# One hybrid decoder layer on 8 cores: new orders for TensorE, ScalarE, VectorE and the weight tiles

## Chip, cores and metric

The kernel runs on 8 cores of one Trainium2 chip, in two dies (cores 0 to 3 and 4 to 7). The time is that of the slowest core, in device microseconds. All cores run the same program on their own tokens; none sends data to another.

## The reference

One layer of a decoder with two groups of attention heads, for 512 tokens of width 1024, in float32:

```python
u = rmsnorm(h, g_mix)
mq, mk, mv, dq, dk, dv, z = split(u @ w_in)          # w_in: 1024 x 4096 columns
m_out = moba_attention(mq, mk, mv)                   # 8 heads of 64; at 512 tokens: causal attention
d_out = diff_attention(dq, dk, dv)                   # 4 heads: softmax(1) - lam * softmax(2), then rmsnorm
y = concat([m_out, d_out]) * silu(z)
h = h + y @ w_out
gate = sigmoid(rmsnorm(h, g_ple) @ w_ple_gate)
h = h + gate * (p @ w_ple)
return rmsnorm(h, g_final)
```

The first 16 of the 64 elements of each query and key are rotated by position (rope). MoBA selects up to three blocks of 256 keys; 512 tokens have two, so every earlier block is selected.

## The kernel before

**Split.** Each core owns 64 of the 512 tokens, which its copy of x lists first. It computes keys and values of all 512 tokens, and queries, gates and everything behind them for its own 64. The weights therefore pass through every core: 50 tiles of 128 x 1024 numbers (512 KB each), in the order of the list `ORDER` (from which `LOADS`, line 46, is made). `k02` is the third tile of the first keys projection. `USES` is the order in which TensorE is done with them; a semaphore that counts used tiles frees the slots by it.

**Two parts of every number.** TensorE multiplies rounded operands. To keep float32 accuracy, ScalarE rounds every operand (the high part, `..._hi`), VectorE subtracts that from the original (the low part, `..._lo`, `..._rest`), and TensorE adds three products: high by high, high by low, low by high. A weight tile thus passes through a landing slot (`raw`, 4 slots), ScalarE (`weights_hi`, line 680) and VectorE (`weights_lo`, line 1033) before TensorE can use it. Nine such split tiles fit in `ring`.

**The head.** x comes in nine pieces: piece 0 and piece 1 are the two halves of x's first 128 rows, and each of pieces 2 to 8 is a further 128 rows. `x_hi(i)` (line 864) and `x_lo(i)` (line 1274) split them. The first two weight tiles come in two halves: `first_hi(k)`, `first_lo(k)` (lines 854, 1264) split the halves of tile 0, `second_hi(k)`, `second_lo(k)` (lines 859, 1269) those of tile 1. SP's queue carries, in this order: x pieces 0 to 2, the first half of tile 1, piece 3, its second half, pieces 4 to 6, tile 2, pieces 7 and 8, small constants, tile 3, the rope table, and then tiles 4 onwards. ScalarE's queue carries both halves of tile 0. The load of tile 4 waits for `first_lo(1)`, that of tile 5 for `second_lo(1)`, that of each later tile j for `weights_lo(j - 4)`, since they go into the same slots.

**TensorE in the head.** After nine matmuls on zeros, it runs `keys(0, kt)` for kt = 0, 1, 2, ...: 12 matmuls of 512 columns each, for four groups of 128 tokens in four PSUM banks (`ow`, `tr`, `sc`, `ou`). `keys(0, 0)` needs pieces 0 and 1 and the first half of tile 0; `keys(0, 1)` piece 2 and its second half; `keys(0, 2)` and `keys(0, 3)` pieces 3 and 4 and the halves of tile 1; `keys(0, 4)` and `keys(0, 5)` tile 2. A step waits for the high part ahead of its first matmul (line 314) and, in tile 0, for the low part of the weights ahead of its second (line 317):

```python
if j == 0 and t == 0:
    pe_eng.wait_ge(w0_lo, kt + 1)
mm(banks[t][:, :], u_h, w_l, start=False, stop=False)
```

**Order of the work.** Nothing is scheduled at run time. Each engine's order is a list of calls written out at the end of its block, and each engine runs its list in order: a step that waits holds up every step behind it. Semaphores alone connect the lists.

**Behind the head.** `own_chunk` projects queries and gates of the core's own tokens, `token_sums` the norm of x, `values` the values; `turn_keys`, `score`, `maxima`, `exponentials`, `turn_pair`, `turn_probs` and `weigh_values` are attention; `mix_out` is the output projection, `embed` p by w_ple, `turn_h` and `gate` the last projection, in three groups of columns (512, 256, 256). The tail after it: ScalarE copies each group (`gate_low`, line 789) and takes the tanh (line 796), VectorE sums and multiplies (lines 1187, 1196, 1201), and the final norm follows.

Of the kernel before, what the change touches and what calls it, by code (L numbers as in the profile page):

```python
# [27 lines left out]
def tiles(text):  # L28
# [3 lines left out]
ORDER = tiles("k00 k01 k02 q00 k03 q01 q02 q03 v00 z00 z01 v01 z02 v02 z03 q10 v03 q11 k10 q12 k11 q13 k12 z10 k13 "  # L32
              "v10 z11 z12 z13 v11 out00 v12 v13 out01 out10 out11 ple00 out02 out12 out03 out13 ple10 gate10 "
              "gate00 gate11 gate01 gate02 gate03 gate12 gate13")
USES = tiles("k00 k01 k02 q00 q01 q02 q03 k03 v00 z00 z01 v01 z02 z03 v02 q10 v03 q11 k10 q12 k11 q13 z10 k12 k13 "
             "v10 z11 z12 z13 v11 out00 v12 v13 out01 out10 out11 ple00 out02 out12 out03 out13 ple10 gate10 "
# [33 lines left out]
def build_program(nc, x_t, x_own, p_t, w_all, g_mix, g_ple, g_subln, g_final, lams, rope, mask_in, consts, out):  # L70
# [6 lines left out]
    with ctx:  # L77
# [215 lines left out]
        def _(pe_eng):  # L293
# [273 lines left out]
            own_chunk(0, 1)  # L567
            own_chunk(0, 2)
            token_sums()
# [15 lines left out]
            turn_keys(3)  # L585
            values(0, 4)
            score(2)
            own_chunk(1, 3)
            values(0, 5)
            own_chunk(2, 0)  # L590
            values(0, 6)
            values(0, 7)
            own_chunk(2, 1)
            keys(1, 0)
            turn_pair(0)
            keys(1, 1)
            score(3)
            weigh_values(0)
            own_chunk(2, 2)
            keys(1, 2)  # L600
            turn_pair(1)
            keys(1, 3)
            weigh_values(1)
            own_turn(1)
            own_chunk(2, 3)
            weigh_values(2)
            keys(1, 4)
            weigh_values(3)
            own_chunk(3, 0)
            keys(1, 5)  # L610
            head_sums()
            keys(1, 6)
            head_rstd()
            keys(1, 7)
            own_turn(2)
            values(1, 0)
            values(1, 1)
            own_chunk(3, 1)
            turn_keys(4)
            own_chunk(3, 2)  # L620
            own_chunk(3, 3)
            score(4)
            turn_keys(5)
            values(1, 2)
            turn_keys(6)
            values(1, 3)
            turn_keys(7)
            own_turn(3)
            score(5)
            mix_out(0, 0)  # L630
            values(1, 4)
            score(6)
            turn_probs(4)
# [3 lines left out]
            turn_probs(5)  # L637
            values(1, 7)
            mix_out(0, 1)
            mix_out(1, 0)  # L640
            turn_probs(6)
            weigh_values(4)
            weigh_values(5)
            turn_probs(7)
            mix_out(1, 1)
            weigh_values(6)
            embed(0)
            weigh_values(7)
            mix_out(0, 2)
            mix_out(1, 2)  # L650
            mix_out(0, 3)
# [13 lines left out]
            gate(1, 2)  # L665
            gate(2, 1)
            gate(1, 3)
# [4 lines left out]
        def _(act):  # L672
# [215 lines left out]
            x_hi(7)  # L888
            token_square(4)
            token_square(5)  # L890
            token_square(6)
            x_hi(8)
            own_operand(2)
            weights_hi(3)
            table_copy()
            weights_hi(4)
            token_square(7)
            weights_hi(5)
            weights_hi(6)
            weights_hi(7)  # L900
            own_operand(3)
            weights_hi(8)
            token_means()
            weights_hi(9)
            k_evict(0, 0)
            own_copy(0)
            k_evict(0, 1)
            k_evict(0, 2)
            weights_hi(10)
            k_evict(0, 3)  # L910
            weights_hi(11)
            weights_hi(12)
            k_round(0)
            lambda_exps()
            q_round(0)
            k_round(1)
            weights_hi(13)
            k_round(2)
            weights_hi(14)
            exponentials(0)  # L920
            weights_hi(15)
            weights_hi(16)
            exponentials(1)
            k_round(3)
            weights_hi(17)
            weights_hi(18)
            own_copy(1)
            weights_hi(19)
# [3 lines left out]
            v_round(0, 3)  # L932
            scale_second(0)
            exponentials(2)
            weights_hi(20)
            maps_round(0)
            weights_hi(21)
            exponentials(3)
            scale_second(1)
            weights_hi(22)  # L940
            embed_operand()
            weights_hi(23)
            maps_round(1)
            weights_hi(24)
            weights_hi(25)
            own_copy(2)
            weights_hi(26)
            weights_hi(27)
            weights_hi(28)
            z_gate(0)  # L950
            head_squares()
            head_means()
            weights_hi(29)
            head_wide()
            weights_hi(30)
            k_evict(1, 0)
            k_evict(1, 1)
            weights_hi(31)
            k_evict(1, 2)
            k_evict(1, 3)  # L960
            weights_hi(32)
            q_round(1)
            weights_hi(33)
            k_round(4)
            weights_hi(34)
            weights_hi(35)
            y_round(0)
            k_round(5)
            own_copy(3)
            exponentials(4)  # L970
            weights_hi(36)
            k_round(6)
            weights_hi(37)
            normalise(4)
            weights_hi(38)
            exponentials(5)
            z_gate(1)
            weights_hi(39)
            k_round(7)
            probs_round(4)  # L980
            normalise(5)
            exponentials(6)
            weights_hi(40)
            normalise(6)
            weights_hi(41)
            exponentials(7)
            v_round(1, 0)
            probs_round(5)
            v_round(1, 1)
            v_round(1, 2)  # L990
            v_round(1, 3)
            weights_hi(42)
            probs_round(6)
            normalise(7)
            weights_hi(43)
            weights_hi(44)
            probs_round(7)
            y_round(1)
            weights_hi(45)
            y_round(2)  # L1000
# [3 lines left out]
            h_square(0)  # L1004
            h_turned_hi(1)
            h_square(1)
            weights_hi(48)
            h_turned_hi(2)
            h_turned_hi(3)
            weights_hi(49)  # L1010
            h_square(2)
            h_square(3)
# [14 lines left out]
        def _(dve):  # L1027
# [263 lines left out]
            x_lo(6)  # L1291
            x_lo(7)
            square_sum(4)
            square_sum(5)
            lambda_sums()
            square_sum(6)
            weights_lo(3)
            x_lo(8)
            weights_lo(4)
            weights_lo(5)  # L1300
            square_sum(7)
            weights_lo(6)
            weights_lo(7)
            weights_lo(8)
            scales()
            own_sum(0)
            queries_rotate(0)
            weights_lo(9)
            keys_rotate(0)
            weights_lo(10)  # L1310
            weights_lo(11)
            k_rest(0)
            k_rest(1)
            q_rest(0)
            weights_lo(12)
            weights_lo(13)
            maxima(0)
            weights_lo(14)
            k_rest(2)
            maxima(1)  # L1320
            reciprocals(0)
            weights_lo(15)
            reciprocals(1)
            weights_lo(16)
            weights_lo(17)
            own_sum(1)
            maxima(2)
            weights_lo(18)
            map_weights()
            map_scale(0)  # L1330
            v_rest(0, 0)
            k_rest(3)
            v_rest(0, 1)
            v_rest(0, 2)
            v_rest(0, 3)
            join(0)
            weights_lo(19)
            reciprocals(2)
            maps_rest(0)
            maxima(3)  # L1340
            weights_lo(20)
            reciprocals(3)
            map_scale(1)
            weights_lo(21)
            join(1)
            output_sum(0)
            weights_lo(22)
            maps_rest(1)
            weights_lo(23)
            output_sum(1)  # L1350
            weights_lo(24)
            own_sum(2)
            output_sum(2)
            weights_lo(25)
            weights_lo(26)
            output_sum(3)
            weights_lo(27)
            weights_lo(28)
            weights_lo(29)
            queries_rotate(1)  # L1360
            z_silu(0)
            head_norm()
            weights_lo(30)
            y_start(0)
            weights_lo(31)
            keys_rotate(1)
            weights_lo(32)
            q_rest(1)
            weights_lo(33)
            k_rest(4)  # L1370
            weights_lo(34)
            maxima(4)
            k_rest(5)
            y_rest(0)
            weights_lo(35)
            reciprocals(4)
            own_sum(3)
            k_rest(6)
            weights_lo(36)
            weights_lo(37)  # L1380
            maxima(5)
            reciprocals(5)
            weights_lo(38)
            embed_operand_lo()
            z_silu(1)
            maxima(6)
            k_rest(7)
            reciprocals(6)
            weights_lo(39)
            maxima(7)  # L1390
            probs_rest(4)
            weights_lo(40)
            weights_lo(41)
            reciprocals(7)
            v_rest(1, 0)
            probs_rest(5)
            v_rest(1, 1)
            v_rest(1, 2)
            v_rest(1, 3)
# [153 lines left out]
```

## Time and profile before

| | |
|---|---|
| median of 2 runs | 186.65 us (186.01 to 187.3) |
| the profiled execution | 186.25 us |
| its slowest core's span (core 2) | 184.1 us |
| spans of all cores | 165.0 to 184.1 us |
| PE, DVE, ACT busy | 94%, 65%, 58% of the span |
| bytes moved | 29.9 MB, 162 GB/s over the span |

The profile is of one execution, on its slowest core; its times are counted from that core's first instruction. Matmuls are pipelined: one of 512 columns is listed with some 0.43 us, and the next one starts before it ends, so the distance between starts is what each costs. The granted clock is a share of TensorE's full speed: 1.00 is 2.4 GHz, 0.50 is 1.2 GHz.

### The profile page before, as it was taken

The numbers are of one execution on the slowest core, as the hardware profiler recorded it, in microseconds if no ns is written. First come the engines' busy times: TensorE is split into PE (matmuls) and PEld (weight loads), VectorE is DVE, ScalarE is ACT, GpSimd is POOL, SyncE is SP. The second block draws the span as 40 slices with busy tenths as digits, with TensorE's granted clock in tenths as the row PEclk, the third lists the DMA queues.
The fourth block names the chain that finished last, engine by engine and source line by source line (L and its number), as shares of the span: only waits on it lengthen the run. The fifth ranks groups of instructions, "written<-read, shape, count | busy, mean of one in ns | idle before, by whom it ended". The sixth has DMA issues, their size and how long they took to land.

```text
span 184.1 us, 2146 instructions; the slowest of 8 cores (165.0 to 184.1 us)
## 1 busy us (share of the span) xinstructions
PE 172.3 (94%) x741; PEld 141.4 (77%) x741; DVE 120.5 (65%) x211; ACT 105.9 (58%) x179; POOL 4.1 (2%) x11
## 2 busy tenths in 40 slices
PE   7899999999999999999999999999999999999900
PEld 5568688888888888888888887888788888858900
DVE  0466997478386661919657397668555698887792
ACT  3569685593536622466636259078457576547561
POOL 2000000200000000000000100000000000000101
PEclk9998888888888888888888888888888888888895
DMA  6899936954637693032756655625591634530002
GB/s 136 162 303 349 308 127 184 279 223 151 192 108 228 163 224 150 0 114 77 256 175 195 221 218 168 188 103 201 168 249 28 216 111 148 194 116 4 0 0 57
DMA packets 9754, 29.90 MB, mean 162 GB/s; under 512 B 1360, under 2 KB 1808, under 8 KB 9744
## 3 DMA queue, kind: packets, MB, share of 16 engines
q1 hardware_dynamic: 9376, 29.14, 50.4%
q10 hardware_dynamic: 368, 0.63, 2.0%
q8 instruction: 6, 0.10, 0.2%
q14 instruction: 4, 0.03, 0.1%
HBM read 29.50 MB, written 0.26 MB: 162 GB/s over the span
## 4 chain that ended last, share of the span: by engine, by line
PE 80%; DMA 5%; ACT 4%; issue 4%; DVE 3%; SPq 1%; POOLq 0%; POOL 0%
PE vb L314 7%; PE vb L317 7%; PE kb L320 7%; PE kb L317 7%; PE kb L314 7%; PE vb L320 7%; DMA arena<-in_x_t 5%; PE ow L372 5%; PE ow L373 5%; PE ou L354 2%; DVE ring L1033 2%; PE ou L453 2%; ACT usplit L864 1%; PE sc L414 1%; PE kb L372 1%
## 5 line engine op out<-in xcount | busy, mean ns | idle before, releaser
L1033 DVE TENSOR_TENSOR ring<-raw_all,ring 128x1024 fp32r<-128x1024 f32 x44 | 53.0, 1218 | 9.3 <-ACT ring L680 9.3
L680 ACT ACTIVATE ring<-raw_all 128x1024 fp32r<-128x1024 f32 x44 | 45.6, 1053 | 6.0 <-DMA raw_all<-in_w_all 3.5
L314 PE MATMUL vb<-ring,usplit 128*128 128x512 f32 x48 | 22.1, 460 | 0.0
L317 PE MATMUL vb<-ring,usplit 128*128 128x512 f32 x48 | 20.8, 434 | 0.0
L320 PE MATMUL kb<-ring,usplit 128*128 128x512 f32 x48 | 20.8, 434 | 0.0
L317 PE MATMUL kb<-ring,usplit 128*128 128x512 f32 x48 | 20.8, 433 | 0.0
L320 PE MATMUL vb<-ring,usplit 128*128 128x512 f32 x48 | 20.8, 433 | 0.0
L314 PE MATMUL kb<-ring,usplit 128*128 128x512 f32 x48 | 20.8, 433 | 0.0
L372 PE MATMUL ow<-ring,uown 128*128 128x512 f32 x32 | 14.5, 452 | 0.0
L373 PE MATMUL ow<-ring,uown 128*128 128x512 f32 x32 | 13.9, 433 | 0.0
L696 ACT ACTIVATE ksplit<-ou 128x512 fp32r<-128x512 f32 x8 | 4.8, 597 | 13.8 <-PE ou L354 10.9
L314 PEld LDWEIGHTS kb<-ring,usplit 128*128 128x128 f32 x48 | 10.5, 219 | 2.1
L320 PEld LDWEIGHTS vb<-ring,usplit 128*128 128x128 f32 x48 | 10.5, 219 | 2.1
L320 PEld LDWEIGHTS kb<-ring,usplit 128*128 128x128 f32 x48 | 10.5, 218 | 2.1
L317 PEld LDWEIGHTS kb<-ring,usplit 128*128 128x128 f32 x48 | 10.5, 218 | 2.1
L314 PEld LDWEIGHTS vb<-ring,usplit 128*128 128x128 f32 x48 | 10.5, 219 | 1.9 <-DVE ring L1033 0.3
L317 PEld LDWEIGHTS vb<-ring,usplit 128*128 128x128 f32 x48 | 10.5, 219 | 1.5
L741 ACT ACTIVATE arena<-sc,nmax 128x512 f32<-128x512 f32 x8 | 5.5, 687 | 10.1 <-DVE nmax L1100 4.8
L1056 DVE TENSOR_TENSOR ksplit<-ou,ksplit 128x512 fp32r<-128x512 f32 x8 | 5.5, 689 | 7.6 <-ACT ksplit L696 7.6
L1100 DVE CUSTOM_DVE_ANT_0 sc<-sc,mask 128x512 f32<-128x512 f32 x8 | 5.6, 698 | 6.4 <-PE sc L416 6.3
L372 PEld LDWEIGHTS ow<-ring,uown 128*128 128x128 f32 x32 | 7.0, 218 | 1.4
L373 PEld LDWEIGHTS ow<-ring,uown 128*128 128x128 f32 x32 | 7.0, 220 | 1.1
(221 smaller groups left out, 330.0 us busy)
## 6 DMA issues: line engine op xcount, KB each, us to landing
raw_all<-in_w_all SPq DMA_DIRECT2D x48, 512.0 KB, 4.5
arena<-in_x_t SPq DMA_DIRECT2D x7, 256.0 KB, 9.2
raw_all<-in_w_all SPq DMA_DIRECT2D x2, 256.0 KB, 9.2
raw_all<-in_w_all ACTq DMA_DIRECT2D x1, 264.0 KB, 4.5
arena<-in_x_t SPq DMA_DIRECT2D x2, 128.0 KB, 4.6
raw_all<-in_w_all ACTq DMA_DIRECT2D x1, 256.0 KB, 6.9
mask<-in_mask_in SPq DMA_DIRECT2D x1, 256.0 KB, 6.8
rope_r<-in_x_own SPq DMA_DIRECT2D x1, 256.0 KB, 6.9
```

The costliest lines, as they stand in the source:

```text
L314: mm(banks[t][:, :], u_h, w_h, start=kt == 0, stop=False)
L317: mm(banks[t][:, :], u_h, w_l, start=False, stop=False)
L320: last = mm(banks[t][:, :], u_l, w_h, start=False, stop=kt == KT - 1)
L354: last = nc.tensor.transpose(ou[:, t * P:(t + 1) * P], ktok[:, t, c], ident)
L372: mm(o[:, :], left, w_h, start=first, stop=False)
L373: return mm(o[:, :], left, w_l, start=False, stop=end)
L680: A(split_slot(j)[0], raw[:, j % RAW, :], ACT.Copy).then_inc(w_hi, 1)
L696: A(ksplit[:, u % 2, 0, :], ou[:, :], ACT.Copy).then_inc(k_hi, 1)
L741: A(probs[:, u % 2, :], sc[:, :], ACT.Exp, scale=-1.0, bias=nmax[:, u:u + 1], accum_out=rsum[:, u:u + 1]).then_inc(exps, 1)
L1033: V_.tensor_tensor(lo, raw[:, j % RAW, :], hi.bitcast(f32), ALU.subtract).then_inc(w_lo, 1)
L1056: V_.tensor_tensor(ksplit[:, u % 2, 1, :], ou[:, :], ksplit[:, u % 2, 0, :].bitcast(f32), ALU.subtract).then_inc(k_lo, 1)
L1100: V_.tensor_tensor_reduce(sc[:, :], sc[:, :], mask[:, :], -1.0, 3e38, ALU.add, ALU.min, nmax[:, u:u + 1]).then_inc(maxes, 1)
```

## The change

The four lists are given new orders; the steps themselves, their waits and SP's list are as they were. The tile order changes in two stretches (`v03`, the second queries and keys; two exchanges in the output tiles), and with it the order of the loads. The diff, cut to the head, to the first steps that differ behind it, and to the tail:

```diff
-ORDER = tiles("... z03 q10 v03 q11 k10 q12 k11 q13 k12 z10 k13 "
-              "v10 z11 z12 z13 v11 out00 v12 v13 out01 out10 out11 ple00 out02 out12 out03 out13 ple10 gate10 "
+ORDER = tiles("... z03 v03 k10 q10 q11 k11 q12 k12 q13 k13 z10 "
+              "v10 z11 z12 z13 v11 v12 out00 v13 out10 out01 out11 ple00 out02 out03 out12 out13 ple10 gate10 "
@@ TensorE
             own_chunk(0, 1)
+            token_sums()
             own_chunk(0, 2)
-            token_sums()
             own_chunk(0, 3)
...
             turn_keys(0)
-            own_turn(0)
             own_chunk(1, 0)
             own_chunk(1, 1)
             turn_keys(1)
+            own_turn(0)
             values(0, 2)
-            turn_keys(2)
             score(0)
...
             turn_h(1)
+            gate(1, 0)
+            gate(0, 0)
+            turn_h(2)
             gate(2, 0)
-            gate(0, 0)
-            gate(1, 0)
-            turn_h(2)
             gate(1, 1)
...
             gate(1, 2)
+            gate(1, 3)
             gate(2, 1)
-            gate(1, 3)
             gate(2, 2)
             gate(2, 3)
@@ ScalarE
             x_hi(0)
             x_hi(1)
             first_hi(1)
+            second_hi(0)
             x_hi(2)
-            second_hi(0)
             x_hi(3)
-            second_hi(1)
+            x_hi(4)
+            x_hi(5)
             token_square(0)
             token_square(1)
             own_operand(0)
-            x_hi(4)
+            second_hi(1)
             token_square(2)
-            x_hi(5)
+            x_hi(6)
+            token_square(3)
+            weights_hi(2)
             own_operand(1)
-            token_square(3)
-            x_hi(6)
-            weights_hi(2)
...
@@ VectorE
             first_lo(0)
             x_lo(0)
             x_lo(1)
+            second_lo(0)
+            x_lo(2)
+            x_lo(3)
             first_lo(1)
-            x_lo(2)
-            second_lo(0)
-            x_lo(3)
+            x_lo(4)
+            square_sum(1)
+            x_lo(5)
             second_lo(1)
-            square_sum(1)
-            x_lo(4)
             square_sum(2)
-            x_lo(5)
+            x_lo(6)
             weights_lo(2)
+            x_lo(7)
...
```

## Rows read from the trace of the kernel before

**Rows 1.** The page: busy time of each engine, share of the span, instructions

```profile
PE 172.3 (94%) x741; PEld 141.4 (77%) x741; DVE 120.5 (65%) x211; ACT 105.9 (58%) x179; POOL 4.1 (2%) x11
```

**Rows 2.** Waits of PE, 11 to 162 us: total, times, longest

```profile
PE ow L314 <- DVE ring L1033: 0.4, 1, 0.4
```

**Rows 3.** Busy time by stretch, core 2: length, engines' us (instructions), clock, DMA, GB/s

```profile
5.80:11.60 5.80, 5.03 (x19) 3.40 (x20) 3.02 (x5) 2.79 (x6) 0.00 (x0) 1.00 0.83 242
11.70:176.30 164.60, 162.92 (x714) 135.13 (x713) 113.23 (x190) 98.31 (x162) 2.26 (x3) 0.81 0.53 167
...
19.66:162.49 142.83, 142.56 (x620) 119.15 (x620) 96.20 (x159) 82.18 (x124) 1.71 (x2) 0.81 0.54 171
...
175.23:180.80 5.57, 0.00 (x1) 0.00 (x0) 5.33 (x19) 3.51 (x12) 0.67 (x1) 0.88 0.00 0
```

**Rows 4.** The table of cores: span and mean granted clock

```profile
core 2: 184.1 us, clock 0.821
...
core 4: 165.0 us, clock 0.968
...
core 6: 181.9 us, clock 0.817
```

**Rows 5.** Timeline of PE, core 2: start, duration, instruction, idle time before

```profile
9.04 0.39 PE L317 MATMUL ou<-ring,usplit 128*128 128x512 f32 x1
9.27 0.40 PE L320 MATMUL ou<-ring,usplit 128*128 128x512 f32 x1
...
10.11 0.40 PE L317 MATMUL ow<-ring,usplit 128*128 128x512 f32 x1
...
16.24 0.43 PE L314 MATMUL ow<-ring,usplit 128*128 128x512 f32 x1
...
19.13 0.43 PE L320 MATMUL ou<-ring,usplit 128*128 128x512 f32 x1
19.93 0.55 PE L314 MATMUL ow<-ring,usplit 128*128 128x512 f32 x1 [0.36 <-DVE ring L1033]
```

**Rows 6.** Timeline of ACT, core 2, the head

```profile
8.94 0.72 ACT L864 ACTIVATE usplit<-arena,raw_all 128x512 fp32r<-128x512 f32 x1 [0.19 <-DMA arena<-in_x_t]
11.17 0.63 ACT L859 ACTIVATE ring<-raw_all 128x512 fp32r<-128x512 f32 x1 [1.51 <-DMA raw_all<-in_w_all]
11.85 0.72 ACT L864 ACTIVATE usplit<-arena,raw_all 128x512 fp32r<-128x512 f32 x1
...
13.03 1.14 ACT L805 ACTIVATE arena<-arena 128x512 f32<-128x512 f32 x2
...
14.38 0.71 ACT L864 ACTIVATE usplit<-arena,raw_all 128x512 fp32r<-128x512 f32 x1
```

**Rows 7.** Timeline of DVE, core 2, the head

```profile
8.78 0.69 DVE L1264 TENSOR_TENSOR ring<-raw_all,ring 128x512 fp32r<-128x512 f32 x1 [0.81 <-ACT ring L854]
...
12.60 0.75 DVE L1274 SCALAR_TENSOR_TENSOR usplit<-arena,raw_all,usplit 128x512 fp32r<-128x512 f32 x1
13.27 0.68 DVE L1269 TENSOR_TENSOR ring<-raw_all,ring 128x512 fp32r<-128x512 f32 x1
```

**Rows 8.** DMA issues, 0 to 30 us: count, KB each, median us to landing

```profile
raw_all<-in_w_all SPq DMA_DIRECT2D x8, 512.0 KB, 7.6
```

**Rows 9.** Timeline of ACT, core 2, the tail

```profile
173.95 0.38 ACT L789 ACTIVATE arena<-tr 64x256 f32<-64x256 f32 x1 [1.00 <-PE tr L531]
174.23 0.71 ACT L796 ACTIVATE arena<-arena,hrs 64x512 f32<-64x512 f32 x1
```

**Rows 10.** Busy time by stretch, core 4, columns as in rows 3

```profile
4.90:6.87 1.97, 0.19 (x2) 0.03 (x1) 0.51 (x1) 1.17 (x3) 0.00 (x0) 1.00 1.12 302
...
7.81:11.23 3.42, 3.42 (x9) 2.65 (x8) 3.25 (x6) 3.07 (x6) 0.00 (x0) 0.50 1.04 377
```

**Rows 11.** Timelines of ACT and of PE on core 0

```profile
10.40 0.72 ACT L864 ACTIVATE usplit<-arena,raw_all 128x512 fp32r<-128x512 f32 x1 [0.94 <-DMA arena<-in_x_t]
...
9.20 0.39 PE L317 MATMUL ow<-ring,usplit 128*128 128x512 f32 x1
```

More of the change, by code:

```diff
@@ L29, in tiles @@
     return [(t[:-2], int(t[-2]), int(t[-1])) for t in text.split()]
-ORDER = tiles("k00 k01 k02 q00 k03 q01 q02 q03 v00 z00 z01 v01 z02 v02 z03 q10 v03 q11 k10 q12 k11 q13 k12 z10 k13 "
-              "v10 z11 z12 z13 v11 out00 v12 v13 out01 out10 out11 ple00 out02 out12 out03 out13 ple10 gate10 "
+ORDER = tiles("k00 k01 k02 q00 k03 q01 q02 q03 v00 z00 z01 v01 z02 v02 z03 v03 k10 q10 q11 k11 q12 k12 q13 k13 z10 "
+              "v10 z11 z12 z13 v11 v12 out00 v13 out10 out01 out11 ple00 out02 out03 out12 out13 ple10 gate10 "
               "gate00 gate11 gate01 gate02 gate03 gate12 gate13")
-USES = tiles("k00 k01 k02 q00 q01 q02 q03 k03 v00 z00 z01 v01 z02 z03 v02 q10 v03 q11 k10 q12 k11 q13 z10 k12 k13 "
-             "v10 z11 z12 z13 v11 out00 v12 v13 out01 out10 out11 ple00 out02 out12 out03 out13 ple10 gate10 "
+USES = tiles("k00 k01 k02 q00 q01 q02 q03 k03 v00 z00 z01 v01 z02 z03 v02 v03 k10 q10 q11 k11 q12 q13 k12 k13 z10 "
+             "v10 z11 z12 z13 v11 out00 v12 out10 v13 out01 out11 ple00 out02 out03 out12 out13 ple10 gate10 "
              "gate00 gate11 gate01 gate02 gate03 gate12 gate13")
@@ L584, in _ @@
             score(1)
-            turn_keys(3)
             values(0, 4)
-            score(2)
             own_chunk(1, 3)
+            turn_keys(2)
             values(0, 5)
-            own_chunk(2, 0)
             values(0, 6)
             values(0, 7)
+            score(2)
+            turn_keys(3)
+            keys(1, 0)
+            keys(1, 1)
+            turn_pair(0)
+            own_chunk(2, 0)
             own_chunk(2, 1)
-            keys(1, 0)
-            turn_pair(0)
-            keys(1, 1)
             score(3)
+            keys(1, 2)
+            keys(1, 3)
             weigh_values(0)
+            turn_pair(1)
             own_chunk(2, 2)
-            keys(1, 2)
-            turn_pair(1)
-            keys(1, 3)
             weigh_values(1)
+            keys(1, 4)
+            weigh_values(2)
+            own_chunk(2, 3)
             own_turn(1)
-            own_chunk(2, 3)
-            weigh_values(2)
-            keys(1, 4)
+            keys(1, 5)
             weigh_values(3)
+            keys(1, 6)
+            head_sums()
+            keys(1, 7)
             own_chunk(3, 0)
-            keys(1, 5)
-            head_sums()
-            keys(1, 6)
             head_rstd()
-            keys(1, 7)
             own_turn(2)
             values(1, 0)
+            turn_keys(4)
             values(1, 1)
+            turn_keys(5)
+            score(4)
             own_chunk(3, 1)
-            turn_keys(4)
             own_chunk(3, 2)
             own_chunk(3, 3)
-            score(4)
-            turn_keys(5)
+            turn_keys(6)
             values(1, 2)
-            turn_keys(6)
+            score(5)
+            own_turn(3)
             values(1, 3)
[L627 to L630, printed above, removed]
+            turn_probs(4)
             values(1, 4)
             score(6)
-            turn_probs(4)
+            turn_probs(5)
+            turn_keys(7)
+            mix_out(0, 0)
             values(1, 5)
@@ L896, in _ @@
             weights_hi(4)
+            token_square(6)
             token_square(7)
+            own_operand(2)
             weights_hi(5)
@@ L945, in _ @@
             weights_hi(25)
+            weights_hi(26)
+            z_gate(0)
             own_copy(2)
-            weights_hi(26)
             weights_hi(27)
+            head_squares()
             weights_hi(28)
-            z_gate(0)
-            head_squares()
+            weights_hi(29)
+            weights_hi(30)
             head_means()
-            weights_hi(29)
-            head_wide()
-            weights_hi(30)
             k_evict(1, 0)
             k_evict(1, 1)
-            weights_hi(31)
+            head_wide()
             k_evict(1, 2)
             k_evict(1, 3)
+            weights_hi(31)
             weights_hi(32)
+            k_round(4)
             q_round(1)
             weights_hi(33)
-            k_round(4)
+            k_round(5)
             weights_hi(34)
+            exponentials(4)
+            k_round(6)
+            own_copy(3)
+            y_round(0)
             weights_hi(35)
[L967 to L970, printed above, removed]
             weights_hi(36)
-            k_round(6)
+            z_gate(1)
             weights_hi(37)
             normalise(4)
+            exponentials(5)
+            normalise(5)
+            probs_round(4)
+            k_round(7)
+            embed_operand()
             weights_hi(38)
-            exponentials(5)
-            z_gate(1)
+            exponentials(6)
+            probs_round(5)
             weights_hi(39)
[L979 to L982, printed above, removed]
             weights_hi(40)
+            exponentials(7)
+            weights_hi(41)
             normalise(6)
-            weights_hi(41)
-            exponentials(7)
             v_round(1, 0)
-            probs_round(5)
             v_round(1, 1)
@@ L1335, in _ @@
             v_rest(0, 3)
+            weights_lo(18)
+            maxima(2)
             join(0)
+            k_rest(3)
             weights_lo(19)
+            maxima(3)
             reciprocals(2)
-            maps_rest(0)
-            maxima(3)
             weights_lo(20)
             reciprocals(3)
+            maps_rest(0)
             map_scale(1)
@@ L1358, in _ @@
             weights_lo(28)
+            z_silu(0)
             weights_lo(29)
-            queries_rotate(1)
-            z_silu(0)
+            weights_lo(30)
             head_norm()
-            weights_lo(30)
-            y_start(0)
+            keys_rotate(1)
             weights_lo(31)
-            keys_rotate(1)
+            k_rest(4)
+            q_rest(1)
             weights_lo(32)
-            q_rest(1)
             weights_lo(33)
-            k_rest(4)
-            weights_lo(34)
             maxima(4)
             k_rest(5)
+            y_start(0)
+            reciprocals(4)
+            k_rest(6)
+            own_sum(3)
+            weights_lo(34)
+            maxima(5)
+            weights_lo(35)
+            z_silu(1)
             y_rest(0)
[L1375 to L1378, printed above, removed]
             weights_lo(36)
+            reciprocals(5)
             weights_lo(37)
-            maxima(5)
-            reciprocals(5)
+            probs_rest(4)
+            maxima(6)
+            k_rest(7)
             weights_lo(38)
             embed_operand_lo()
-            z_silu(1)
-            maxima(6)
-            k_rest(7)
+            probs_rest(5)
             reciprocals(6)
+            maxima(7)
             weights_lo(39)
-            maxima(7)
-            probs_rest(4)
             weights_lo(40)
+            reciprocals(7)
             weights_lo(41)
-            reciprocals(7)
             v_rest(1, 0)
-            probs_rest(5)
             v_rest(1, 1)
```

126 lines of the change are left out of this document (59 added, 67 removed).

## The prediction, made before the result was known

> **What bounds the kernel now.** I read the page first: PE is busy 172.3 of 184.1 us, DVE and ACT about 120 and 106 [rows 1]. A busy PE is not yet a bound, so next came the waits of PE alone between 11 and 162 us: one wait of 0.4 us is all there is [rows 2]. The busy times by stretch say the same: from 19.66 to 162.49 us PE is busy 142.56 of 142.83 us [rows 3]. In that stretch no order of ScalarE or VectorE can gain anything; only PE's own work and its clock count. The table of cores gives the clock: the slowest core has a mean of 0.821, core 4 has 0.968 and ends 19 us sooner with the same program [rows 4]. On core 2 the granted clock is 1.00 up to 11.6 us and 0.81 from 11.7 to 176.3 us [rows 3]. Matmuls of 512 columns then start every (19.13 - 16.24) / 11 = 0.263 us [rows 5].
>
> So what can move are three places: the head before 19.93 us, where PE takes its operands as they land; the tail behind PE's last matmul; and the clock. Whatever PE loses in the head, it carries to the end, because there is no idle time behind it to absorb it.
>
> The sum is made against the profiled execution, 186.25 us: a span of 184.1 on core 2 and 2.15 around it. That is 0.4 under the median of the runs (186.65) and inside their spread.
>
> **Head, the main term.** The second piece of the keys projection, `keys(0, 1)`, needs on PE: the high part of x piece 2 (`x_hi(2)`), and from its second matmul on the low part of the first weight tile's second half (`first_lo(1)`). Before, `x_hi(2)` runs at 8.94 us [rows 6] and `first_lo(1)` at 8.78 us [rows 7], and that second matmul starts at 10.11 us [rows 5]. The change puts on ScalarE `second_hi(0)` ahead of `x_hi(2)`, and on VectorE `second_lo(0)`, `x_lo(2)` and `x_lo(3)` ahead of `first_lo(1)`. Both engines run in order, so everything now stands behind the landing of the second tile's first half. SP's order of these loads is not changed, so I keep their landings. On core 2:
>
> - `second_hi(0)` starts at 11.17, after 1.51 us of waiting for its DMA [rows 6]; it was ACT's next step already, so this time stays.
> - `x_hi(2)` takes the slot behind it, 11.85 to 12.57, where x piece 3's rounding now stands without a DMA wait [rows 6]. `x_hi(3)` follows 0.65 later, 12.5 to 13.2.
> - VectorE: `second_lo(0)` keeps its time, and `x_lo(2)` starts at 12.60 [rows 7]. Its steps then follow at 0.67 us (12.60 to 13.27), so `x_lo(3)` starts at 13.27 and `first_lo(1)` at 13.94; with its 0.69 it ends at 14.63.
> - PE's second matmul of `keys(0, 1)`: 14.65 instead of 10.11, a stall of 4.5 us.
>
> Before, PE waits once more at 19.13, for the low part of tile 2: 0.80 from start to start instead of 0.26 [rows 5]. With PE 4.5 us later that wait is covered: 0.54 comes back, and **+4.0 us** remain.
>
> Is something else late next? From 14.65, `keys(0, 3)` begins after 23 matmuls of 0.263, at 20.7. It needs `second_lo(1)`, now behind `x_hi(4)`, `x_hi(5)`, two squares and a copy. Taking for `x_hi(4)` its old start of 14.38 as the latest, then 0.65 each for two x steps, 1.14 for the squares, 0.4 and 0.63, the high part is done near 17.9 and the low part at 18.6 [rows 6, 7]: 2 us in hand. Tile 2 comes about 3 us behind that, 21.9, and PE asks for it at 20.7 + 3.15 = 23.9. The load of tile 4 on SP's queue waits for `first_lo(1)`: it is issued 5 us later, near 14.7, and with 7.6 us to landing [rows 8], 1.04 for the high and 1.23 for the low part it is ready at 24.6. PE wants it in `keys(0, 6)`, after two key steps, the table and one own chunk, beyond 31 us. Tile 5 and those behind it have the same cover or more. Without it, each us of lateness would be a us at the end.
>
> **The middle.** All other moves (turned keys, own chunks, scores, rounding steps, the exchanges v03/q10/k10 and out01/out10 in the tile order) cost nothing by the rows: they issue the same instructions, ACT and DVE are busy 82 and 96 of 142.8 us there, and PE, now 4 us later, gives every one of them more time. As a lower bound, the 0.27 us that PE lacks of that stretch is all that could be gained. The upper bound is a wait that the old order lacks. Where one engine's order is misjudged, it costs about one step, 1.2 us; I take 0.
>
> **The tail.** PE ends at 175.23, and 5.57 us of DVE and ACT work follow, of which DVE is busy 5.33 [rows 3]: VectorE bounds this stretch. It begins with `gate_mul(0)`, held by ACT's copy of the second gate group at 173.95 and the tanh at 174.23 [rows 9]. Placing `gate(1, 3)` ahead of `gate(2, 1)` ends that group four 256-column matmuls earlier, 4 x 0.13 = 0.5 us. The third group ends when it did. DVE's chain starts 0.5 sooner, then meets ACT's copy of the third group, which does not: I take **-0.3**, between -0.5 and 0.
>
> **The clock.** PE now stands nearly idle from 9.5 to 14.6 us, and the rows show two things that this could do.
> - Core 4 stood idle in 4.90 to 6.87 but for 0.19 us, and was then granted 0.50 for 3.42 us, when it was already busy again [rows 10]. That level is 1.2 GHz. The other cores' shorter waits were not followed by it. If a gap of 3 to 5 us brings the same here and all of it falls on matmuls, it costs 3.42 x (1 - 0.50 / 0.81) = 1.3 us.
> - On core 2 the clock fell from 1.00 to 0.81 some 5 us after the first real matmul. If it falls as late after the restart, about 5 us of matmuls run at the head's 0.23 us (9.04 to 9.27) instead of 0.263 [rows 5]: 5 x (1 - 0.23 / 0.263) = 0.6 us back.
>
> The Trainium skill ("TensorE: Matmul & The Clock Gate", Part 1) has idleness as the array's throttled default and activity as what releases it. By that rule the first effect is certain and the sum is 191.3; core 4 agrees with it.
>
> Both probably happen, and on core 2 part of the slow stretch falls before 14.65, while nothing runs. I take 0, with ends -0.6 and +1.3.
>
> **Sum:** 186.25 + 4.0 - 0.3 + 0 = 189.95, so **190.0 us**, 1.8% over the median. The slowest core stays core 2: on core 0 x piece 3 lands at 10.40 and sets the pace, so `x_lo(3)` starts near 11.15 and `first_lo(1)` ends near 12.5: PE's matmul comes 3.3 us behind its old 9.20 [rows 11].
>
> **Rivals.**
> - *Half clock after the gap (slower by over 2%).* The same stall, then 1.3 us lost at 0.50 with the clock back at 0.81: 191.3. For it: core 4, with a shorter gap. Against: only one of eight cores showed it, and a late fall to 0.81 pays part of it back. It decides from 0.4 us on, since 2% lies at 190.4. 0.40.
> - *No stall, or a small one.* If the slowest core gets its pieces as early as core 0 [rows 11], the stall is 3 us or less and the time 188.5 to 189. If the moved steps were not on PE's path at all, only the tail remains: 186. Against it: the queue orders and the semaphores of `keys(0, 1)` leave no way round. 0.10 for an end under 188.
> - *The clock stays up.* Core 4, with its mean of 0.968, took 165.0 us [rows 4]. If the gap pulled the cores' dense stretches apart and the fall to 0.81 did not come, the time is 165.0 + 2.9 + 2.15 = 170. The Trainium skill (same page, same part) has a limiter that slows a whole die once three of its cores run dense matmuls; here core 6 has a mean of 0.817 and core 4, of the same die, 0.968, so the trace agrees only in part. Against: six of eight cores fell, and from 20 us on all are dense again. 0.04.
>
> **How the numbers follow.** Forecast 0.46, with its own range 188.3 to 190.4; the rivals 0.40, 0.10 and 0.04. About 2% (3.7 us) is what a measurement of this kernel can tell from no change. Under it, on either side, lie the forecast and the second rival: same 0.56. Slower is the first rival, 0.40; faster the third, 0.04. The range 187.4 to 191.7 leaves out the third, most of the second, and little of the first: its low end is a stall of 1.5 us, its high end the half clock and 0.4 of a wait.
>
> **What would show it.** Right: PE idle on the slowest core from about 9.5 to 14.6 but for one matmul, that wait ended by VectorE's `first_lo(1)`, no wait for tile 2 near 20 to 24, a dense PE to the end, the last matmul 3.5 to 4.5 us later. ScalarE's `x_hi(2)` should follow `second_hi(0)` directly. The granted clock between 11 and 20 us decides between forecast and first rival. Wrong: a start of `keys(0, 1)`'s second matmul near 10, new PE waits beyond 25 us, or a last matmul before 177 us.

## The result, and the profile after

The changed kernel took **171.94 us** in the median, the kernel before 186.46: a ratio of 0.920, 95% interval [0.917, 0.923]. The forecast was 190.0 us, with a range up from 187.4. The prediction was wrong in its term for the clock, which stood at 0. In some executions the granted clock of two or more cores falls to 0.81 in the head and stays there to the end ("held" below): in this comparison 10 of 10 of the kernel before and 2 of 11 of the changed one, so the ratio compares 10 held executions with 9 that were not.

The page, two lines of it (as rows 1, with the span):

```profile
span 169.6 us, 2146 instructions; the slowest of 8 cores (164.9 to 169.6 us)
...
PE 153.1 (90%) x741; PEld 123.7 (73%) x741; DVE 119.7 (71%) x211; ACT 105.9 (62%) x179; POOL 4.6 (3%) x11
```

DVE and ACT are busy as long as before [rows 1], PE 19 us less, with the same 741 instructions. A faster clock would do that. The table of cores, beside [rows 4], shows it:

```profile
core 2: 169.6 us, clock 0.967
...
core 5: 168.9 us, clock 0.968
core 6: 167.0 us, clock 0.990
```

Next, busy time by stretch on core 2, the slowest in both kernels (columns as in rows 3). First the kernel before, cut at four events: the second matmul of `keys(0, 1)`, the start of `keys(0, 4)`, the first turn of h, and PE's last matmul:

```profile
10.11:19.93 9.82, 9.46 (x37) 7.18 (x35) 6.37 (x10) 8.53 (x15) 0.00 (x0) 0.84 1.01 324
19.93:162.91 142.98, 142.73 (x620) 119.14 (x620) 96.32 (x159) 82.09 (x123) 1.71 (x2) 0.81 0.54 171
162.91:175.23 12.32, 12.31 (x64) 9.83 (x64) 9.80 (x22) 7.43 (x23) 0.54 (x1) 0.81 0.10 38
175.23:184.12 8.89, 0.00 (x1) 0.00 (x0) 5.33 (x19) 3.51 (x12) 0.67 (x1) 0.74 0.14 30
```

Then the changed kernel, cut at the same events, with the gap ahead of them:

```profile
8.80:14.97 6.17, 1.15 (x3) 0.29 (x1) 2.68 (x5) 3.21 (x6) 0.00 (x0) 0.72 0.99 346
14.97:24.61 9.64, 9.64 (x36) 7.85 (x37) 7.99 (x12) 8.03 (x15) 0.00 (x0) 0.82 0.86 275
24.61:149.76 125.15, 124.42 (x621) 102.05 (x619) 92.91 (x155) 79.94 (x120) 2.13 (x2) 1.00 0.58 184
149.76:160.95 11.19, 11.19 (x65) 8.60 (x64) 9.57 (x21) 7.76 (x23) 0.54 (x1) 1.00 0.12 44
160.95:169.60 8.65, 0.00 (x0) 0.00 (x0) 5.08 (x19) 3.25 (x12) 0.67 (x1) 0.74 0.14 30
```

The ledger of the two profiled spans: start of `keys(0, 4)` 19.93 to 24.61, +4.7; the dense middle 142.98 to 125.15, -17.8; up to PE's last matmul 12.32 to 11.19, -1.1; behind it 8.89 to 8.65, -0.2. Together -14.5, from 184.1 to 169.6. The middle has the same matmuls almost without gaps in both: 125.15 / 142.98 = 0.875, at a clock of 1.00 instead of 0.81. Matmuls of 512 columns start 0.227 us apart at 1.00 ((24.61 - 21.89) / 12, in `keys(0, 3)`) and 0.263 at 0.81; in proportion to the clock it would be 0.213, and what keeps the distance above that isn't shown. So the trace says where the time went. It doesn't say that the change raised the clock: core 4 of the kernel before had the faster clock too [rows 4].

The stall itself came as it was worked out. Timelines of the changed kernel on core 2: ACT, DVE, PE (start, duration, instruction, idle time before):

```profile
11.63 0.63 ACT L859 ACTIVATE ring<-raw_all 128x512 fp32r<-128x512 f32 x1 [3.82 <-DMA raw_all<-in_w_all]
...
12.29 0.69 DVE L1269 TENSOR_TENSOR ring<-raw_all,ring 128x512 fp32r<-128x512 f32 x1 [5.32 <-ACT ring L859]
12.90 1.41 DVE L1274 SCALAR_TENSOR_TENSOR usplit<-arena,raw_all,usplit 128x512 fp32r<-128x512 f32 x2
14.23 0.68 DVE L1264 TENSOR_TENSOR ring<-raw_all,ring 128x512 fp32r<-128x512 f32 x1
...
13.01 0.76 PE L314 MATMUL ow<-ring,usplit 128*128 128x512 f32 x1 [3.83 <-ACT usplit L864]
14.97 0.79 PE L317 MATMUL ow<-ring,usplit 128*128 128x512 f32 x1 [1.20 <-DVE ring L1264]
```

ACT waits 3.82 us for the first half of tile 1, with `x_hi(2)` behind it in its list; DVE waits 5.32 us for ACT's rounding of it; and PE's second matmul starts at 14.97, where 14.65 was worked out. Here the half tile itself landed half a microsecond later than in [rows 6]. Behind the gap, PE on core 2 was granted half of its full clock for 3.4 us (0.50, the third number from the end):

```profile
14.97:18.35 3.38, 3.38 (x8) 2.70 (x9) 2.88 (x5) 3.38 (x8) 0.00 (x0) 0.50 1.05 342
```

### The profile page after: what moved, and what is told of

Same layout as the page of the kernel before. It is cut to its first block, busy times and chain, and to the rows that moved or that the text cites. A ratio compares the mean times of both kernels' runs of the same rounds, so it can differ in the third digit from the quotient of the medians.

```text
span 169.6 us, 2146 instructions; the slowest of 8 cores (164.9 to 169.6 us)
## 1 busy us (share of the span) xinstructions
PE 153.1 (90%) x741; PEld 123.7 (73%) x741; DVE 119.7 (71%) x211; ACT 105.9 (62%) x179; POOL 4.6 (3%) x11
## 4 chain that ended last, share of the span: by engine, by line
PE 76%; DVE 7%; DMA 6%; issue 5%; ACT 3%; SPq 1%; POOLq 0%; POOL 0%; ACTq 0%
PE vb L314 7%; PE vb L320 6%; PE vb L317 6%; PE kb L314 6%; PE kb L320 6%; PE kb L317 6%; DMA raw_all<-in_w_all 6%; PE ow L372 4%; PE ow L373 4%; DVE usplit L1033 2%; PE ou L354 2%; DVE ring L1033 1%; PE ow L317 1%; ACT vsplit L735 1%; PE kb L372 1%
## 5 line engine op out<-in xcount | busy, mean ns | idle before, releaser
L680 ACT ACTIVATE ring<-raw_all 128x1024 fp32r<-128x1024 f32 x44 | 45.1, 1052 | 2.2 <-DMA raw_all<-in_w_all 1.2
L314 PE MATMUL vb<-ring,usplit 128*128 128x512 f32 x48 | 19.9, 414 | 0.0
L320 PE MATMUL vb<-ring,usplit 128*128 128x512 f32 x48 | 18.8, 391 | 0.0
L317 PE MATMUL vb<-ring,usplit 128*128 128x512 f32 x48 | 18.7, 390 | 0.0
L314 PE MATMUL kb<-ring,usplit 128*128 128x512 f32 x48 | 18.7, 390 | 0.0
L320 PE MATMUL kb<-ring,usplit 128*128 128x512 f32 x48 | 18.7, 390 | 0.0
L317 PE MATMUL kb<-ring,usplit 128*128 128x512 f32 x48 | 18.7, 389 | 0.0
L372 PE MATMUL ow<-ring,uown 128*128 128x512 f32 x32 | 13.2, 412 | 0.4 <-DVE uown L1155 0.4
L373 PE MATMUL ow<-ring,uown 128*128 128x512 f32 x32 | 12.6, 393 | 0.0
L320 PEld LDWEIGHTS vb<-ring,usplit 128*128 128x128 f32 x48 | 9.0, 188 | 2.0
L317 PEld LDWEIGHTS kb<-ring,usplit 128*128 128x128 f32 x48 | 9.0, 188 | 1.9
L320 PEld LDWEIGHTS kb<-ring,usplit 128*128 128x128 f32 x48 | 9.0, 188 | 1.9
L314 PEld LDWEIGHTS kb<-ring,usplit 128*128 128x128 f32 x48 | 9.0, 188 | 1.9
L314 PEld LDWEIGHTS vb<-ring,usplit 128*128 128x128 f32 x48 | 9.0, 188 | 1.7
L317 PEld LDWEIGHTS vb<-ring,usplit 128*128 128x128 f32 x48 | 9.1, 189 | 1.5
L314 PE MATMUL ow<-ring,usplit 128*128 128x512 f32 x8 | 3.7, 460 | 4.6 <-ACT usplit L864 4.6
L372 PEld LDWEIGHTS ow<-ring,uown 128*128 128x128 f32 x32 | 6.0, 188 | 2.1 <-DVE usplit L1033 0.8
```

Of the source, the lines that this page charges most:

```text
L314: mm(banks[t][:, :], u_h, w_h, start=kt == 0, stop=False)
L320: last = mm(banks[t][:, :], u_l, w_h, start=False, stop=kt == KT - 1)
L372: mm(o[:, :], left, w_h, start=first, stop=False)
L373: return mm(o[:, :], left, w_l, start=False, stop=end)
L680: A(split_slot(j)[0], raw[:, j % RAW, :], ACT.Copy).then_inc(w_hi, 1)
```

## The experiments

**Theories.** *Gap:* PE's idle stretch in the head keeps the clock from being held. *Orders:* the new orders behind the head do. *Place:* the hold comes and goes with chip and job; the change has no large part in it and costs its stall. Seven jobs ran on six chips; each timed the kernel before beside its experiments.

### The head, undone and done alone

e1: the changed kernel with the old head on PE, ScalarE and VectorE.

```diff
             x_lo(1)
+            first_lo(1)
+            x_lo(2)
             second_lo(0)
-            x_lo(2)
             x_lo(3)
-            first_lo(1)
...
```

> The changed kernel with the old order of the head on all three engines, so that PE no longer waits for first_lo(1). If the gap in the head keeps the clock up: the granted clock falls to 0.81 near 11.6 us again on most cores, mean 0.81 to 0.83, 185 to 187 us. If the new orders behind the head do it: the clock stays at 1.00, PE has no gap, and the time is 166 to 169 us.

e2: the kernel before with the new head's first steps.

```diff
-            x_hi(2)
             second_hi(0)
+            x_hi(2)
...
-            first_lo(1)
-            x_lo(2)
             second_lo(0)
+            x_lo(2)
             x_lo(3)
+            first_lo(1)
```

> The kernel before with only the moved head steps: second_hi(0) ahead of x_hi(2), and second_lo(0), x_lo(2), x_lo(3) ahead of first_lo(1). If the gap does it: 0.50 for some 3 to 7 us in the head of some cores, then 1.00, mean 0.96 to 0.99, 170 to 173 us in most runs. If the orders behind the head do it: 0.81 as before and the stall on top, 188 to 190 us.

e3: the kernel before, PE alone waits.

```diff
                     if j == 0 and t == 0:
                         pe_eng.wait_ge(w0_lo, kt + 1)
+                    if j == 0 and t == 0 and kt == 1:
+                        pe_eng.wait_ge(w_lo, 1)
```

> The kernel before with no order changed; PE alone waits, ahead of the second matmul of keys(0, 1), for the low part of the second tile (near 12.6 to 14 us instead of 9.2 to 10.1). If an idle PE is what matters: clock 0.96 to 0.99, 169 to 172 us. If the moved steps of ScalarE, VectorE or their DMA timing matter: 0.81 and 188 to 190 us.

e4: the kernel before without its matmuls on zeros (`WARM = 0`).

> The kernel before without the nine matmuls on zeros. No gap behind the first real matmul, but PE starts at 0.50. If the gap in the dense stretch is needed: 0.81 from near 12 to 15 us on, 186 to 188 us. If it is enough that matmuls begin slowly at 0.50: mean clock 0.97 to 0.99, 166 to 169 us.

None of the expected pictures came, because here the **kernel before took 171.4 us** (7 executions, none held). e1 took 171.65, e2 175.45 in the five of six that were not held, e3 174.9, e4 172.1. On this chip the clock fell to 0.81 in all four profiled executions, but only for spells. Core 0 of e1, by stretch:

```profile
6.00:15.00 9.00, 8.58 (x31) 6.99 (x32) 5.86 (x10) 6.32 (x12) 0.00 (x0) 1.00 0.97 291
15.10:30.20 15.10, 15.10 (x64) 12.29 (x63) 12.95 (x19) 11.24 (x18) 0.00 (x0) 0.81 0.76 242
30.30:160.00 129.70, 126.52 (x640) 103.09 (x638) 97.21 (x170) 84.41 (x138) 3.65 (x3) 1.00 0.56 174
```

A spell of 15 us, and PE runs on without a pause when it ends. The stall has its price where nothing is held: 4.1 us for e2's steps (175.45 beside 171.38), 3.5 for a bare wait of PE.

### The changed kernel again, beside its old head

> The changed kernel once more. The four runs before this one were made where the kernel before itself took 171.4 us and its clock fell to 0.81 for short stretches only. If the gain of 8% belongs to the change, it shows here too: 160 to 165 us where the kernel before takes 171, or 171 to 172 where it takes 186. If it is a matter of where the clock is held at 0.81, and the change itself costs its stall: 174 to 176 us where the kernel before takes 171.

> The changed kernel with the old head, beside the changed kernel itself. Where the kernel before takes 171 us: 171 to 172, 3 to 4 us under the changed kernel, by the stall. Where it takes 186 us with the clock held at 0.81: 185 to 187 if the gap in the head is what keeps the clock up, 166 to 169 if the orders behind the head do it.

On another chip the kernel before took 168.9 where it was not held (2 of 8 were), the changed kernel 171.6: ratio **1.018** [1.015, 1.021]. With the old head 1.004 [1.002, 1.006], 2 of 6 held. Of the loss of 1.8%, the head is 1.4 points. *Orders* falls as an explanation of the gain: with the new orders behind the old head the kernel is still held.

### Counting

e7 and e8 are e5's and e6's kernels, e9 is e3's. e10 is the kernel before with a pause of PE behind the head:

```diff
             keys(0, 5)
+            pe_eng.wait_ge(rested, 1)
             own_chunk(0, 0)
...
+            pool.wait_ge(tile_used, 3)
+            G.memset(vsplit[:, :, :, :].rearrange("p t s c -> p (t s c)")[:, 0:2560].bitcast(f32), 0.0).then_inc(rested, 1)
             token_pow()
```

> The changed kernel in more executions beside the kernel before, to count in how many of each the clock is held at 0.81 to the end (185 us and more). If the change itself guards against it: rarely here (1 in 5 or less), clearly oftener in the kernel before. If it is chance or place: about equally often in both, and where neither is held the changed kernel is 2 to 4 us slower, by the stall in the head.

> The changed kernel with the old head, counted in the same way. If the gap in the head is the guard: held as often as the kernel before. If the orders behind the head are: as rarely as the changed kernel. Where it is not held: within 1 us of the kernel before, since the stall is gone.

> The kernel before with nothing but PE's wait for the low part of the second tile ahead of the second matmul of keys(0, 1), counted in the same way. If an idle PE in the head is the guard: held as rarely as the changed kernel, and 2 to 4 us slower than the kernel before where neither is held. If not: held as often as the kernel before.

> The kernel before with a pause of PE of some 3 us ahead of own_chunk(0, 0), near 27 us: PE waits for a memset that GpSimd starts when keys(0, 5) is done. If the clock, once held at 0.81, is given back when PE rests: 172 to 175 us where the kernel before is held at 185 to 187. If only the head decides: held as often as the kernel before, then 188 to 190 us. Where nothing is held: 3 us over the kernel before.

e11 is the changed kernel once more:

> The changed kernel and the kernel before once more, in another job. If the change guards against the clock being held at 0.81, the share of its executions at 185 us and more stays at 1 in 5 or less wherever it runs, also where the kernel before is held in most of its own (it was in 10 of 10 in the first comparison, and in 5 of 25 since). If what decides is where and when they run, both are held about equally often. Where neither is held: 1.5 to 2.2% slower.

| kernel | held | ratio where not held |
|---|---|---|
| before, beside e7 to e10 and beside e11 | 3 of 17, 4 of 8 | |
| e7, e11 changed | 0 of 6, 0 of 5 | 1.0185 [1.015, 1.023], 1.018 [1.016, 1.021] |
| e8 changed, old head | 5 of 12 | 1.003 [1.001, 1.006] |
| e9 before, PE waits | 1 of 5 | 1.017 [1.015, 1.019] |
| e10 before, pause behind the head | 1 of 5 | 1.019 [1.017, 1.020] |

The waits of PE in e10 (who, what for, total, times, longest) show that its pause was there:

```profile
PE kb L373 <- POOL vsplit L1483: 2.4, 1, 2.4
```

It did not keep one of five executions from being held, at 189.96 us. At this point *gap* looked well: in e5 to e11 the changed kernel was held in 0 of 15, with its old head in 7 of 18.

### Which property of the head

e12 is e3's kernel again. e13 fills the gap of the changed kernel with matmuls on zeros:

```diff
             keys(0, 0)
+            for _ in range(14):
+                mm(vb0[:, :], qblk[:, 0, 0, :], qblk[:, 0:2, :, :].rearrange("p u s c -> p (u s c)"), start=True, stop=True)
             keys(0, 1)
```

e14: as e3, but the wait stands ahead of `keys(0, 0)` (`kt == 0`). e15: the kernel before with `x_lo(2)` alone ahead of `first_lo(1)`.

> The kernel before with PE's wait for the low part of the second tile ahead of the second matmul of keys(0, 1), in more executions. If an idle stretch of PE in the head is the guard: held at 0.81 in none or one, and 171 to 172 us. If the moved steps of ScalarE and VectorE are: held in a quarter to a half, like the old head (16 of 51 so far).

> The changed kernel with 14 matmuls on zeros (3.0 us) between keys(0, 0) and keys(0, 1), where PE is idle. The clock is not halved then, so some 1 us is saved where it was: 169.5 to 171 us. If the guard is that real matmuls pause: held in none or one. If it is PE's idleness or the slow start at 0.50 behind it: held in a quarter to a half.

> The kernel before with keys(0, 0) itself waiting for the low part of the second tile, near 12.6 to 14 us: no interruption, but all real matmuls later, and begun at 0.50. If a dense stretch while the loads run at their peak trips the hold, whenever it begins: held in a quarter to a half. If a start that is late, spread over the cores or at half clock is enough: none or one. Time where it is not held: 172 to 175 us (the three microseconds of keys(0, 0) are lost too).

> The kernel before with x_lo(2) alone ahead of first_lo(1): the second matmul of keys(0, 1) is 0.7 to 1 us later, which the wait for tile 2 covers at full clock. Time where it is not held: 168.5 to 169.3 us. If any interruption guards: held in none or one. If it takes 3 us: held in a quarter to a half, as the kernel before.

The kernel before was not held once in 17 executions (168.9 us). e12 was held in 3 of 7, ratio 1.0165 [1.011, 1.022]; e13 in 1 of 7, 1.010 [1.007, 1.014]; e14 in 0 of 6, 1.036 [1.032, 1.040]; e15 in 3 of 12, 1.002 [0.998, 1.007]. The bare wait leaves a gap of about the same length: ahead of the first two matmuls of `keys(0, 1)` PE idles 2.1 us in e12's trace and 2.7 in the changed kernel's (means of the eight cores). It is no guard all the same: *gap* in its plain form falls. e13 and e14 decide nothing here, since the kernel before beside them was never held; and 3 of 7 (e12) and 3 of 12 (e15) beside 0 of 17 suggest that the share is not a matter of the job alone. e13 shows what part of the stall is half clock. On its core 1, the stretch of zeros and the 35 matmuls from the second one of `keys(0, 1)` on, all at 1.00:

```profile
8.10:11.40 3.30, 3.30 (x16) 2.73 (x15) 1.29 (x3) 1.86 (x3) 0.00 (x0) 1.00 1.04 376
12.80:20.87 8.07, 8.07 (x35) 6.67 (x36) 6.41 (x9) 8.07 (x15) 0.00 (x0) 1.00 0.94 287
```

In the changed kernel itself, cores 5 and 6 begin the same 35 matmuls within 0.02 us of each other. Core 5, then core 6:

```profile
13.93:18.06 4.13, 4.13 (x10) 3.30 (x11) 3.21 (x6) 4.13 (x9) 0.00 (x0) 0.50 0.99 338
13.93:23.90 9.97, 9.97 (x35) 8.12 (x36) 7.90 (x12) 8.45 (x15) 0.00 (x0) 0.79 0.92 308
...
13.91:21.97 8.06, 8.06 (x35) 6.68 (x36) 6.47 (x10) 8.06 (x15) 0.00 (x0) 1.00 1.01 331
```

Core 5 was granted 0.50 for 4.1 us of them and needs 1.9 us more; its span is 1.9 us longer. There the gap is paid twice, as idle time and as half clock. The two gaps were not alike: ahead of these matmuls core 5 was idle for 3.8 us and core 6 for 2.2, since core 6 had begun `keys(0, 0)` 1.1 us later and run its first matmuls 0.43 us apart.

### Side by side once more

> The changed kernel again, beside the kernel before and the pure wait of PE. If its head guards against the hold: none or one held at 185 us and more, whatever the others show. If the hold is chance: about as often as the kernel before (9 of 57 so far). Where neither is held: 1.5 to 2.2% slower, 171.3 to 172.2 us beside 168.5 to 169.

> The kernel before with PE's wait ahead of the second matmul of keys(0, 1), in the same job as the changed kernel. If the gap in PE is a guard: none or one held. If it is not: a fifth to a half, as in the job before (3 of 7). Time where it is not held: 171.3 to 172.2 us.

The kernel before: 169.0 us, 0 of 11 held. The changed kernel: 1 of 6 held, 1.015 [1.010, 1.020]. The pure wait: 2 of 6 held, 1.015 [1.010, 1.020]. A held execution of the changed kernel took 190.09 us.

### A version without the wait for tile 2

Where nothing is held, the old head still waits. The waits of PE of e8, core 2, from 11 to 160 us:

```profile
PE ow L314 <- DVE ring L1033: 1.3, 1, 1.3
PE ou L354 <- DVE arena L1044: 1.2, 1, 1.2
PE kb L372 <- DVE ring L1033: 0.5, 1, 0.5
```

The first is tile 2, 0.36 us of idle time at the slower clock in [rows 5]. Core 5 of that same execution of the kernel before, which was not held, waited 1.24 us for it. e18 is the kernel before with tile 2's rounding earlier and `lambda_sums` later:

```diff
             x_hi(5)
+            weights_hi(2)
             own_operand(1)
             token_square(3)
             x_hi(6)
-            weights_hi(2)
...
             square_sum(5)
-            lambda_sums()
             square_sum(6)
...
             weights_lo(9)
+            lambda_sums()
             keys_rotate(0)
```

> The kernel before with ScalarE's weights_hi(2) directly behind x_hi(5), and VectorE's lambda_sums (0.7 us) moved from the head to behind weights_lo(9). If PE's waits in the old head (0.6 to 1.4 us for tile 2, 0.9 us ahead of own_chunk(0, 3) at full clock) sit on the path to the end: 168.0 to 168.6 us, 0.2 to 0.5% under the kernel before. If one wait only turns into the other: within 0.2 us of it. Held at 0.81 in some executions, like the kernel before.

Ratio **0.996** [0.994, 0.998] where not held, 168.2 us, 1 of 10 held beside 5 of 13 of the kernel before. Its slowest core, from 13.3 to 160 us, has no wait for a weight tile left (six others still wait once, 0.4 to 1.2 us, for a later tile):

```profile
PE ow L372 <- DVE uown L1155: 0.4, 1, 0.4
PE ou L507 <- DVE arena L1171: 0.4, 1, 0.4
```

## Why the prediction was wrong, point by point

- **What bounds the kernel:** right. PE is dense in the middle in both kernels, and the middle's length went with the clock (142.98 us at 0.81, 125.15 at 1.00).
- **The head, +4.0:** the mechanism was right to a third of a microsecond (14.97 for 14.65). Its worth was judged at 0.81. Where neither kernel is held, the matmuls of the head run at 1.00, the old head waits for tile 2 for up to 1.3 us where I read 0.54 (1.24 us stood in the trace of the kernel before, on core 5), and more of the stall falls into that wait: the whole change costs 2.6 to 3.1 us (1.5 to 1.85% of 169), in four jobs. With both held it cost 1.6 to 1.9 us in the first comparison (188.0 to 188.4 beside 186.46), half of the 3.7 that the sum has for head and tail; no held execution of the changed kernel was profiled, so where the rest went stays open.
- **The middle, 0:** right, the clock apart. The one wait of 0.4 us there (for VectorE's last part of y) isn't new: cores 4 and 5 of the kernel before, which were not held, have it too.
- **The tail, -0.3:** -0.2 on core 2, from 8.89 to 8.65.
- **The clock, 0 between -0.6 and +1.3: this step failed.** Between the two profiled executions the clock of core 2 in the middle went from 0.81 to 1.00, and with it went 17.8 us. Half clock after the gap came as the upper end has it (0.50 for 3.4 us on core 2; 1.9 us lost on core 5), on four of the eight cores. The lower end was far off. I took the granted clock of one execution for a property of the kernel, and gave the case of a clock that stays up 0.04, with the argument that six of eight cores had fallen. That is one draw, not six: cores fall in pairs and together. The rival's mechanism (the gap pulls the cores apart) isn't what the runs bear out either; that its time came near, 170 worked out and 171.9 measured, is in part luck. Its base, core 4's 165.0 us, is one core's: the slowest of eight took 166.5 to 167.0 in e5's job where the kernel before was not held. Core 4's 165.0 us in the same execution [rows 4] should have told me that the kernel has two times, 17 us apart, and that no forecast of one time was worth much until it was known how often each comes.
- **The Trainium skill's limiter** ("TensorE: Matmul & The Clock Gate", Part 1): a die with three dense cores is to be slowed as a whole and to stay slow while the load lasts. The runs disagree: all eight cores of the changed kernel were dense from 25 to 150 us (PE busy for 124.3 of 125) at a granted clock of 1.00, and single pairs were held while the other pair of their die was not.

**What caused the gain of 8%:** in that comparison the kernel before was held and the changed one mostly not; that is shown. That the change brought this about is **not settled**. For it: 10 of 10 against 2 of 11 there, and 9 of 44 against 1 of 21 in the four jobs that have timed both since. Against it: the bare wait of PE, with a gap of about the same length, is held in 6 of 24, and in the seven jobs the kernel before, unchanged, mostly runs in 168.8 to 171.4 us (14 of 81 held). How often it is held went from 0 of 17 to 4 of 8 between jobs, and the order of the kernels turned as well: on the two chips of e12 to e17 the kernel before was held in none of 28, the bare wait in 5 of 13, the changed kernel in 1 of 6. Which chip the first comparison ran on isn't known, nor whether the executions of the two kernels alternated there, and no later job met a place where the kernel before was held always; so the same comparison there wasn't tried with the old head. Shown on three chips, in four jobs, is only this: where the clock is not held, the change makes the kernel 1.5 to 1.85% slower, and most of that is the head (in the two jobs, on two chips, that timed the old head beside it).

## What to carry to other kernels

Before a change of a kernel bound by TensorE is judged, look at the granted clock of every core and of several executions: with two levels 17 us apart, a comparison of medians measures how often each came. A step of VectorE placed ahead of one that TensorE waits for costs what it waits for itself, here a DMA landing, and the idle time can be paid again as half clock. Look for the waits that exist at the fast clock, too; a core at the slow one hides them (for tile 2, 0.36 us on core 2 of the kernel before and 1.24 on its core 5).

## What the runs showed of the hardware

- The hold at 0.81 concerns pairs of cores (0 and 1, 2 and 3, ...): in each of the 39 held executions whose cores are on record, both cores of a pair were held or neither (mean clocks of 0.81 to 0.84 where held), one pair alone in 31 of them.
- In the profiled kernel before it began at 11.6 us on core 2 [rows 3] and lasted until PE had stopped. On the chip of e1 to e4 the clock fell to 0.81 in spells (15 us on core 0 of e1; some later in the span, as from 64 to 75 us on its core 5) that ended while PE was dense.
- A pause of PE of 2.4 us near 27 us, seen in an execution of e10 that was not held, did not keep another from being held (189.96 us).
- In the changed kernel's profiled execution cores 0, 1, 2 and 5 were granted 0.50 behind the gap, after 3.1, 2.0, 5.0 and 3.8 us of idle time ahead of `keys(0, 1)`'s first two matmuls; cores 3, 4, 6 and 7 were not, after 2.2, 0.5, 2.2 and 2.5.
- The clock column can miss a slow stretch: core 6's first real matmuls start 0.43 us apart, as core 2's do at 0.50, while its column says 1.00. The distance of the starts shows it.
- Matmuls on zeros in the gap kept the clock up behind it: on all eight cores of e13's trace the matmuls there start 0.23 us apart. That brought about 1 us (1.0% over the kernel before instead of 1.5 to 1.85%, in different jobs).
